# Second-half attention weights made two items ahead, with a smaller DMA descriptor scratch and shared search scratch

## The chip, the cores and the metric

One core of a Trainium2 chip. The metric is the device time of one execution in microseconds; the median of several runs counts.

## What is computed

A two-layer decoder trunk over 512 tokens of 1024 channels, all in float32. Each layer has a mixer (pooling, sliding-window attention with sinks, a gated short convolution, differential attention) and a PEER channel mixer, which fetches 8 x 16 single-neuron experts for each token and so moves nearly all of the kernel's bytes. Cut to what matters here:

```python
def hybrid_layer(x, ...):
    z = rms_norm(x, norm1_g) @ w_in
    y_a = pool_mixer(p_a, w_pool)
    y_b = swa_sink_attention(q_b, k_b, v_b, ...)      # 4 heads, window 128, softmax with a sink
    y_c = short_conv_mixer(h_c, b_c, c_c, conv_w)
    y_d = diff_attention(q_d, k_d, v_d, ..., lam)     # 4 heads, softmax(map 0) - lam * softmax(map 1)
    x = x + concat_head_norm(y_a, y_b, y_c, y_d) @ w_out
    return x + peer_ffn(rms_norm(x, norm2_g), w_query, sub_keys, peer_u, peer_v)

def peer_ffn(xn, w_query, sub_keys, peer_u, peer_v):
    sk = einsum('thcd,ckd->thck', q, sub_keys)        # 8 heads, 2 halves, 128 keys
    top_s, top_i = top_k(sk, 16)                      # key search
    best_s, best_pos = top_k(all 16 x 16 sums, 16)    # expert search
    gate = softmax(best_s)
    h = einsum('thkd,td->thk', peer_u[idx], x)        # gathered rows, 8 x 16 per token
    return einsum('thk,thkd->td', gate * gelu(h), peer_v[idx])
```

## The kernel before

**Halves and two strands.** The 512 tokens are worked in two halves of 256 for each layer, four mixers in all: m = 0 and 1 for layer 0, m = 2 and 3 for layer 1. m = 1 and m = 3 are the second halves. While the experts of half m are fetched and summed (the peer strand), the mixer of half m + 1 runs between (the mixer strand). Each of TensorE, VectorE and ScalarE runs its own order of the two, fixed when the program is built by `interleave`: it steps through 64 chunks of the peer strand and puts between them as many slices of the mixer (each up to a `yield`) as the costs of `work` allow, about one attention slice for a chunk, now and then two or none. TensorE does its slices ahead of the chunk (`slices_first`), VectorE and ScalarE behind it. In a trace, layer 0's second-half attention lies at about 400 to 580 us and layer 1's at about 1755 to 1895.

**A chunk** is four gathers. GpSimd issues each (line 479) into one of 11 slots of `gather`, 128 rows of 8192 B, once TensorE has freed the slot (`s_yc`). VectorE takes the dot products of the four with the tokens (line 1513), ScalarE makes Gelu (1082), four amplitudes (1089) and four diagonals (1097), and TensorE multiplies and adds into `ysum` (810), which frees the slots one by one. On VectorE, behind the dot products, stands the search for the next head, by chunk number modulo 4: the key search (lines 1406 to 1422) at 0, the expert search (1406 to 1444) at 1, nothing at 2, the gate (1480, 1481) at 3. ScalarE has the gate's exponential (1061) at 1. The search's tiles are `cand`, `cand2`, `sc2` and `hot`; VectorE alone uses them.

**An attention item** is one head of one 128-token tile; a mixer has 16 (items 0 to 7 of a second half are window attention, with at most 256 keys, items 8 to 15 differential, 384 and then 512 keys in two maps). An item goes through: scores on TensorE (610), bias and row maximum on VectorE (`attn_bias`, 1242 to 1252), exponential on ScalarE (`attn_exp`, 913 and 917), weights on VectorE (`attn_weights`, 1259 to 1267), transpose on TensorE (619), copy to `pt` on ScalarE (865), product with the values on TensorE (630), copy to `yT` on ScalarE (865). `AHEAD` says how many items hold a place in the score tile `sc`, 4 in first halves and 2 in second ones. Six banks of PSUM are used in turn by all jobs of the mixer (`JOBS`); a job waits until its bank's job of six before is emptied.

In slice a of a second half before the change, TensorE transposes item a, makes the scores of item a + 2 and the output of item a - 1; VectorE does bias(a + 2) and at the slice's end weights(a + 1); ScalarE copies the transposed item and the last output, and at the slice's end makes exp(a + 2). So the weights of item a are ended at the end of VectorE's slice a - 1, one slice ahead of their transpose:

```python
if half and a + ahead < ITEMS:       # ScalarE, end of slice a
    attn_exp(a + ahead)
if half and a + 1 < ITEMS:           # VectorE, end of slice a
    attn_weights(a + 1)
```

The score tile and the SBUF around it leave little room: `dynamic_dma_scratch_size` bytes of every partition are set aside for the descriptors of GpSimd's transfers.

Of the kernel before, what the change touches and what calls it, by code (L numbers as in the profile page):

```python
# [27 lines left out]
P = 128  # L28
HALF = 256
# [4 lines left out]
PAD = 16  # L34
HEADS, TOPK, NKEYS = 8, 16, 128
# [13 lines left out]
NV = 3  # L49
AHEAD = (4, 2)  # L50

# [9 lines left out]
ITEMS = 16  # L61
# [159 lines left out]
def build(nc, x_d, wall_d, small_d, consts_d, g2b_d, late_d, uv_d, out_d):  # L221
# [3 lines left out]
    with ctx:  # L225
        def sb(name, *shape, dt=f32):
            return ctx.enter_context(nc.sbuf_tensor(name, [P, *shape], dt))
# [6 lines left out]
        xnT = sb("xnT", KD, HALF)  # L234
        shared = sb("shared", 16 * HALF + 512)
        zt = shared[:, 0:10 * HALF].rearrange("p (i t) -> p i t", t=HALF)

        sc = [shared[:, 10 * HALF:10 * HALF + 2048].rearrange("p (s m k) -> p s m k", s=n, m=2) for n in AHEAD]
        qT = shared[:, 0:16 * HALF].rearrange("p (i t) -> p i t", t=HALF)
# [19 lines left out]
        pt_all = sb("pt", 1024)  # L259
        pt = [pt_all[:, :].rearrange("p (s k) -> p s k", s=n) for n in AHEAD]  # L260
        ss = sb("ss", 4)
# [11 lines left out]
        top_f = sb("top_f", 2, TOPK)  # L273
        scratch = sb("scratch", 768)
        hot = scratch[:, 0:512].rearrange("p (k a) -> p k a", a=TOPK)
        sc2 = scratch[:, 512:768].rearrange("p (c k) -> p c k", c=2)
        pool_sum = scratch[:, 0:2 * (PAD + HALF)].rearrange("p (i t) -> p i t", i=2)
        cand = sb("cand", TOPK, TOPK)
        cand2 = sb("cand2", TOPK, TOPK)
        best_v = sb("best_v", TOPK)  # L280
# [68 lines left out]
        def bank_of(m, name):  # L349
            return bank[JOB_AT[m, name] % BANKS]  # L350
# [134 lines left out]
        def mixer_pe(pe, m):  # L485
# [136 lines left out]
            def attn_out(a):  # L622
                swa, t, h, k0 = item(m, a)
                ps = start(("o", a))
                done(pe, m, ("t", a))
                col = (h // 2) * 64 if swa else P + h * 64
                rows = slice(64 * (h % 2), 64 * (h % 2) + 64)
                n = t + 1 - k0
                for b in range(n):
                    mm = nc.tensor.matmul(ps[rows, 0:P], vAll[:, k0 + b, col:col + 64],  # L630
                                          ptb[:, a % ahead, b * P:(b + 1) * P], start=b == 0, stop=b == n - 1)
                mm.then_inc(s_ready, 1)
# [195 lines left out]
        def mixer_act(act, m):  # L828
# [103 lines left out]
            def empty_turned(a):  # L932
                swa, t, h, k0 = item(m, a)
                cols = (t + 1 - k0) * P
                empty(("t", a), ptb[:, a % ahead, 0:cols], bank_of(m, ("t", a))[:, 0:cols])

# [6 lines left out]
            tile = [slice(t * P, (t + 1) * P) for t in range(TT)]  # L943
            for a in range(ahead - 1 + half):
                attn_exp(a)
# [5 lines left out]
            for a in range(ITEMS + 1 if m else plan.sums):  # L951
                if a < ITEMS:
                    if half == 0 and a + ahead - 1 < (ITEMS if m else 12):
                        attn_exp(a + ahead - 1)
                    empty_turned(a)
# [9 lines left out]
                if m:  # L965
                    if a == plan.sums:
                        root(("ys", 0), 3 * m + 1)
                    if half and a + ahead < ITEMS:

                        attn_exp(a + ahead)  # L970
                    yield
# [176 lines left out]
        def mixer_dve(dve, m):  # L1148
# [178 lines left out]
            attn_weights(0)  # L1327
            if half == 0:
                attn_weights(1)
            if m:  # L1330
                yield
            for a in range(ITEMS + 1 if m else plan.sums):
# [8 lines left out]
                if a in plan.conv:  # L1341
                    conv_tile(plan.conv.index(a))
                if half and a + 1 < ITEMS:

                    attn_weights(a + 1)
                if m:
# [320 lines left out]
```

## Time and profile before

| | us |
|---|---|
| median of 3 runs | 2914.38 (2913.78 to 2915.91) |
| the profiled execution's own time | 2912.42 |
| its span | 2910.6 |
| VectorE / TensorE matmul / ScalarE / GpSimd busy | 2052.5 / 2077.9 / 1063.6 / 1203.3 |
| bytes moved, mean rate | 1173.27 MB, 403 GB/s |

The busy times of engines and the DMA row run beside each other, so they are not to be summed. What bounds the span is seen in the rate at which the DMA engines move bytes and in the chain that ended last, and, stretch by stretch, in the waits of one engine for another.

### The profile page before, as it was taken

Reading aid. Unit: us, or ns where it says so; the run is one execution under the profiler, and the core shown is the slowest. Engines: PE = TensorE matmul, PEld = TensorE weight load, DVE = VectorE, ACT = ScalarE, POOL = GpSimd, SP = SyncE. Lnnn points to the kernel's source line nnn. Section 1 sums busy time; section 2 is a strip of 40 time slices with the busy share of each in tenths; the row PEclk is TensorE's granted clock in tenths of the full one; section 3 lists DMA queues with packets and bytes.
Section 4 is the critical chain, followed back from the end, with each engine's and each line's share of the span. In section 5 each row is a group of like instructions: output and inputs, shape, how many; then the busy total and the mean of one; then the engine's idle time right before and its main releaser. Section 6 shows DMA issues by size and latency. Waiting matters only on the chain.

```text
span 2910.6 us, 37403 instructions
## 1 busy us (share of the span) xinstructions
PE 2077.9 (71%) x12792; PEld 1031.8 (35%) x12792; DVE 2052.5 (71%) x5222; ACT 1063.6 (37%) x3372; POOL 1203.3 (41%) x1028
## 2 busy tenths in 40 slices
PE   8987887777868776677776877776776556555655
PEld 7644443344434432243442533224343111111111
DVE  3565678976667788866658678976657766677665
ACT  3432445623233456323224345633323222222222
POOL 0043343553344445444343444553444444444443
PEclk9998898888888888798887988888888776877687
DMA  6299999999999999999999999999999999999998
GB/s 236 105 422 420 421 421 397 406 419 419 421 421 420 421 421 414 417 421 421 421 420 382 421 421 421 421 418 421 421 420 418 420 419 417 419 418 416 417 417 333
DMA packets 162175, 1173.27 MB, mean 403 GB/s; under 512 B 17984, under 2 KB 18240, under 8 KB 19904
## 3 DMA queue, kind: packets, MB, share of 16 engines
q0 software_dynamic: 147456, 1073.81, 89.1%
q1 hardware_dynamic: 14528, 97.07, 8.2%
q8 instruction: 101, 1.65, 0.2%
q14 instruction: 90, 0.74, 0.1%
HBM read 1168.71 MB, written 2.10 MB: 402 GB/s over the span
## 4 chain that ended last, share of the span: by engine, by line
DMA 53%; PE 21%; DVE 18%; issue 4%; ACT 4%; POOL 0%; SPq 0%; DVEq 0%; POOLq 0%; ACTq 0%
DMA gather<-experts,idx 53%; PE ysum L810 10%; DVE gather L1513 9%; PE bank L533 7%; ACT amp L1089 2%; ACT diag L1097 1%; PE bank L584 1%; ACT gel L1082 1%; DVE shared L1242 1%; PE bank L610 1%; PE bank L555 1%; PE bank L779 1%; PE ysum L542 0%; DVE scratch L1438 0%; DVE scratch L1442 0%
## 5 line engine op out<-in xcount | busy, mean ns | idle before, releaser
L479 POOL DMA_INDIRECT gather<-experts,idx x1024 | 1203.1, 1175 | 1684.3 <-PE ysum L810 1323.2
L810 PE MATMUL ysum<-gather,diag 64*64 64x512 f32 x8192 | 1242.9, 758 | 717.0 <-ACT diag L1097 715.8
L1513 DVE CUSTOM_DVE_ANT_0 gather<-gather,xc 128x1024 f32<-128x1024 f32 x1024 | 1230.0, 1224 | 685.6 <-DMA gather<-experts,idx 647.6
L810 PEld LDWEIGHTS ysum<-gather,diag 64*64 64x64 f32 x8192 | 362.3, 170 | 1501.5 <-ACT diag L1097 925.9
L1082 ACT ACTIVATE gel<-hdot 128x4 f32<-128x4 f32 x255 | 52.4, 205 | 1588.8 <-DVE hdot L1513 1578.5
L533 PE MATMUL bank<-xnT,w 128*128 128x256 f32 (+1 forms) x2048 | 464.0, 382 | 11.2 <-DVE xnT L1167 11.2
L533 PEld LDWEIGHTS bank<-xnT,w 128*128 128x128 f32 x2048 | 377.8, 193 | 102.2 <-issue 40.8
L1097 ACT ACTIVATE diag<-cc,amp 128x64 f32<-128x64 f32 x1020 | 269.1, 333 | 8.6 <-PE ysum L810 4.4
L1089 ACT ACTIVATE amp<-gel,gate 128x1 f32<-128x1 f32 x1020 | 216.9, 283 | 8.4
L1082 ACT ACT_TABLE_LOAD x109 | 139.8, 1283 | 1.9
L779 PEld LDWEIGHTS bank<-w,yT 128*128 128x128 f32 x768 | 87.3, 192 | 17.4 <-issue 16.6
L779 PE MATMUL bank<-w,yT 128*128 128x128 f32 x768 | 91.3, 278 | 0.0
L1513 DVE DVE_READ_ACCUMULATOR2_ANT hdot<- 128x1 f32 x1024 | 83.4, 81 | 0.0
L1061 ACT ACT_TABLE_LOAD x64 | 82.1, 1283 | 1.1
L865 ACT ACTIVATE shared<-bank 128x256 f32<-128x256 f32 (+1 forms) x108 | 39.1, 365 | 93.8 <-PE bank L533 93.5
L913 ACT ACTIVATE shared<-shared,st 128x256 f32<-128x256 f32 (+3 forms) x96 | 50.6, 528 | 24.7 <-DVE st L1250 14.6
L685 PE MATMUL bank<-late,shared 128*128 128x128 f32 x252 | 40.5, 304 | 22.1 <-ACT shared L865 22.1
L1242 DVE CUSTOM_DVE_ANT_0 shared<-bank,cc 128x256 f32<-128x256 f32 (+3 forms) x96 | 41.2, 453 | 19.5 <-PE bank L610 18.3
L1192 DVE RECIPROCAL sd<-sd 128x256 f32<-128x256 f32 (+1 forms) x12 | 19.4, 1616 | 46.3 <-ACT sd L860 42.7
L685 PEld LDWEIGHTS bank<-late,shared 128*128 128x128 f32 x252 | 33.3, 204 | 48.3 <-issue 26.1
L584 PEld LDWEIGHTS bank<-w,xnT 128*128 128x128 f32 x384 | 44.1, 192 | 5.1 <-issue 4.9
L584 PE MATMUL bank<-w,xnT 128*128 128x128 f32 x384 | 45.3, 277 | 0.0
(151 smaller groups left out, 1486.2 us busy)
## 6 DMA issues: line engine op xcount, KB each, us to landing
w<-weights SPq DMA_DIRECT2D x82, 1024.0 KB
gather<-experts,idx POOLq DMA_INDIRECT x1024
gather<-weights SPq DMA_DIRECT2D x4, 1024.0 KB, 6.9
y_out<-x SPq DMA_DIRECT2D x4, 512.0 KB
x<-x_in SPq DMA_DIRECT2D x2, 512.0 KB, 4.4
g2b<-g_rows SPq DMA_DIRECT2D x2, 512.0 KB, 12.6
x<-x_in SPq DMA_DIRECT2D x1, 1024.0 KB, 13.3
cc<-consts_in SPq DMA_DIRECT2D x1, 856.0 KB, 11.0
```

What stands on the lines that cost most here:

```text
L479: pool.indirect_dma_start(gather[:, n % SLOTS, :], None, uv_d[m // 2], bass.IndirectOffsetOnAxis(ap=idx[:, g % 2, k:k + 1], axis=0)).then_ ...
L533: mm = nc.tensor.matmul(ps[:, tokens], wt[:, d, :], xnT[:, d, tokens], start=d == 0, stop=d == KD - 1)
L584: mm = nc.tensor.matmul(ps[:, t * P:(t + 1) * P], xnT[:, d, t * P:(t + 1) * P], wt[:, d, :], start=d == 0, stop=d == KD - 1)
L685: mm = nc.tensor.matmul(ps[:, k * P:(k + 1) * P], qT[:, hc, t * P:(t + 1) * P], skt[:, k, :], start=True, stop=True)
L779: mm = nc.tensor.matmul(ps[:, t * P:(t + 1) * P], yT[:, c, t * P:(t + 1) * P], wt[:, c, :], start=n == 0, stop=n == 7)
L810: mm = nc.tensor.matmul(ysum[outs, q * 512:(q + 1) * 512], diag[toks, n % NDIAG, :], gather[toks, n % SLOTS, DM + hf * 512:DM + (hf + 1) * ...
L1061: nc.scalar.activation(gate_e[:, :], best_v[:, :], ACT.Exp, bias=neg_best[:, :], accum_out=gate_s[:, 0:1]).then_inc(s_ge, 1)
L1082: nc.scalar.activation(gel[:, c % 2, :], hdot[:, c % 2, :], ACT.Gelu).then_inc(s_gl, 1)
L1089: nc.scalar.activation(amp[:, c % 2, j:j + 1], gel[:, c % 2, j:j + 1], ACT.Copy, scale=gate[:, c // 4 % 2, k:k + 1]).then_inc(s_a, 1)
L1097: nc.scalar.activation(diag[:, n % NDIAG, :], ident64, ACT.Copy, scale=amp[:, c % 2, j:j + 1]).then_inc(s_dg, 1)
L1242: V.tensor_tensor_reduce(out=at[:, s, mp, 0:cols], in0=bank_of(m, ("s", a, mp))[:, 0:cols], in1=bias, scale=1.0, scalar=-BIG, op0=ALU.add, ...
L1513: e = V.tensor_tensor_reduce(out=gather[:, n % SLOTS, 0:DM], in0=gather[:, n % SLOTS, 0:DM], in1=xc[:, :], scale=1.0, scalar=0.0, op0=ALU. ...
```

## The change

`AHEAD` for second halves goes from 2 to 3, with 3 score places of 1024 elements in place of 2, and `shared` grows by 1024 elements (4096 B of each partition). The transposed tile `pt` keeps its two places (`TURNED`). In slice a, VectorE does bias(a + 3) and at its end weights(a + 2); ScalarE does exp(a + 2) at the slice's start, ahead of its copies. Weights 0 and 1 are made before slice 0. Room comes from `cand2`, which now lies in `scratch`, from `sc2`, which moves to the start of `scratch`, from a `scratch` of 544 in place of 768 elements, and from a descriptor scratch of 2048 B in place of 4096.

```diff
-AHEAD = (4, 2)
+AHEAD = (4, 3)
+TURNED = (4, 2)
...
-        shared = sb("shared", 16 * HALF + 512)
+        shared = sb("shared", 16 * HALF + 1536)
...
-        sc = [shared[:, 10 * HALF:10 * HALF + 2048].rearrange("p (s m k) -> p s m k", s=n, m=2) for n in AHEAD]
+        sc = [shared[:, 10 * HALF:10 * HALF + 1024 * (2 + half)].rearrange("p (s m k) -> p s m k", s=n, m=2)
+              for half, n in enumerate(AHEAD)]
...
-        pt = [pt_all[:, :].rearrange("p (s k) -> p s k", s=n) for n in AHEAD]
+        pt = [pt_all[:, :].rearrange("p (s k) -> p s k", s=n) for n in TURNED]
...
-        scratch = sb("scratch", 768)
+        scratch = sb("scratch", 2 * (PAD + HALF))
...
-        sc2 = scratch[:, 512:768].rearrange("p (c k) -> p c k", c=2)
+        sc2 = scratch[:, 0:256].rearrange("p (c k) -> p c k", c=2)
...
-        cand2 = sb("cand2", TOPK, TOPK)
+
+        cand2 = scratch[:, 0:TOPK * TOPK].rearrange("p (a b) -> p a b", a=TOPK)
...
-            for a in range(ahead - 1 + half):
+            for a in range(ahead - 1):
                 attn_exp(a)
...
-                    if half == 0 and a + ahead - 1 < (ITEMS if m else 12):
+                    if a + ahead - 1 < (ITEMS if m else 12):
                         attn_exp(a + ahead - 1)
...
-                    if half and a + ahead < ITEMS:
-
-                        attn_exp(a + ahead)
                     yield
...
             attn_weights(0)
-            if half == 0:
-                attn_weights(1)
+            attn_weights(1)
...
-                if half and a + 1 < ITEMS:
-
-                    attn_weights(a + 1)
+                if half and a + 2 < ITEMS:
+
+                    attn_weights(a + 2)
...
-    nc = bacc.Bacc("TRN2", target_bir_lowering=False, num_devices=1, dynamic_dma_scratch_size=4096)
+    nc = bacc.Bacc("TRN2", target_bir_lowering=False, num_devices=1, dynamic_dma_scratch_size=2048)
```

ScalarE in layer 0's second half, from the Gelu of a chunk of number 2 modulo 4 through slice 12, before (913 is the exponential of item 14, 865 the copies, 860 the root of the output norms):

```order
L1082 ACTIVATE gel<-hdot 128x4
L1089 ACTIVATE amp<-gel,gate 128x1 x4
L1097 ACTIVATE diag<-cc,amp 128x64 x4
L865 ACTIVATE pt<-bank 128x512
L865 ACTIVATE yT<-bank 64x128
L860 ACT_TABLE_LOAD
L860 ACTIVATE sd<-bank,cc 128x256
L913 ACT_TABLE_LOAD
L913 ACTIVATE shared,st<-shared,st 128x512 x2
L1082 ACT_TABLE_LOAD
```

The same place of the changed kernel (its line numbers are 3 higher here):

```order
L1082 ACTIVATE gel<-hdot 128x4
L1089 ACTIVATE amp<-gel,gate 128x1 x4
L1097 ACTIVATE diag<-cc,amp 128x64 x4
L916 ACT_TABLE_LOAD
L916 ACTIVATE shared,st<-shared,st 128x512 x2
L868 ACTIVATE pt<-bank 128x512
L868 ACTIVATE yT<-bank 64x128
L863 ACT_TABLE_LOAD
L863 ACTIVATE sd<-bank,cc 128x256
L1082 ACT_TABLE_LOAD
```

The same item's exponential moved from behind the copies and the root to right behind the diagonals.

VectorE at the next chunk (number 3 modulo 4), from the gate through slice 13, before: bias of item 15, weights of item 14, the root's reciprocal:

```order
L1480 RECIPROCAL gate_s<-gate_s 128x1
L1481 TENSOR_SCALAR gate<-gate_e,gate_s 128x16
L1242 ISA shared,st<-bank,cc 128x512
L1242 ISA st 128x1
L1242 ISA shared,st<-bank,cc 128x512
L1242 ISA st 128x1
L1252 TENSOR_SCALAR st<-st 128x2
L1264 RECIPROCAL st<-st 128x2
L1265 TENSOR_TENSOR st<-st,neg_lam 128x1
L1266 TENSOR_SCALAR shared<-shared,st 128x512
L1267 SCALAR_TENSOR_TENSOR shared<-shared,st 128x512
L1192 RECIPROCAL sd<-sd 128x256
```

In the changed kernel, weights of item 15, whose exponential ScalarE makes in its slice 13 too:

```order
L1479 RECIPROCAL gate_s<-gate_s 128x1
L1480 TENSOR_SCALAR gate<-gate_e,gate_s 128x16
L1264 RECIPROCAL st<-st 128x2
L1265 TENSOR_TENSOR st<-st,neg_lam 128x1
L1266 TENSOR_SCALAR shared<-shared,st 128x512
L1267 SCALAR_TENSOR_TENSOR shared<-shared,st 128x512
L1192 RECIPROCAL sd<-sd 128x256
```

The bias of item 15 moved one slice up, and the weights in this slice are those of the next item.

## Rows read from the trace of the kernel before

**Rows 1.** Page, sections 2 and 3: rate in 40 slices; gather queue

```profile
GB/s 236 105 422 420 421 421 397 406 419 419 421 421 420 421 421 414 417 421 421 421 420 382 421 421 421 421 418 421 421 420 418 420 419 417 419 418 416 417 417 333
...
q0 software_dynamic: 147456, 1073.81, 89.1%
```

**Rows 2.** Page, section 4: shares of the chain that ended last

```profile
DMA 53%; PE 21%; DVE 18%; issue 4%; ACT 4%; POOL 0%; SPq 0%; DVEq 0%; POOLq 0%; ACTq 0%
```

**Rows 3.** Waits, whole span: total us, times, longest us

```profile
POOL gather L479 <- PE ysum L810: 1323.2, 448, 17.9
```

**Rows 4.** Windows: length, busy us (and count) by engine, clock, DMA share, GB/s

```profile
490.00:520.00 30.00, 21.51 (x129) 8.25 (x129) 23.29 (x58) 14.20 (x43) 12.99 (x10) 0.77 0.89 352
550.00:570.00 20.00, 16.16 (x120) 6.64 (x124) 19.34 (x54) 16.80 (x41) 12.54 (x10) 0.91 0.98 378
```

**Rows 5.** Timelines, 486 to 500 us: start, us, instructions [idle before, releaser]

```profile
486.87 1.05 ACT L1097 ACTIVATE diag<-cc,amp 128x64 f32<-128x64 f32 x4
...
492.98 0.62 DVE L1267 SCALAR_TENSOR_TENSOR shared<-shared,st 128x384 f32<-128x384 f32 x1
...
493.74 0.87 PE L619 MATMUL bank<-cc,shared 128*128 128x128 f32 x3 [6.85 <-DVE shared L1267]
...
496.13 1.12 PE L630 MATMUL bank<-pt,vAll 128*64 128x128 f32 x4
...
496.34 0.56 DVE L1242 CUSTOM_DVE_ANT_0 shared<-bank,cc 128x384 f32<-128x384 f32 x1 [2.74 <-PE bank L610]
...
491.46 0.55 DVE L1242 CUSTOM_DVE_ANT_0 shared<-bank,cc 128x384 f32<-128x384 f32 x1
...
497.17 5.52 PE L810 MATMUL ysum<-gather,diag 64*64 64x512 f32 x32
...
499.46 1.15 POOL L479 DMA_INDIRECT gather<-experts,idx  x1 [17.93 <-PE ysum L810]
```

**Rows 6.** Timeline, 548 to 556 us, VectorE and ScalarE

```profile
549.65 1.05 ACT L1097 ACTIVATE diag<-cc,amp 128x64 f32<-128x64 f32 x4
...
549.96 0.16 DVE L1264 RECIPROCAL st<-st 128x2 f32<-128x2 f32 x1
...
550.61 0.57 ACT L865 ACTIVATE pt<-bank 128x512 f32<-128x512 f32 x1
...
553.28 1.28 ACT L913 ACT_TABLE_LOAD   x1
...
555.91 0.19 ACT L913 ACTIVATION_READ_ACCUMULATOR shared<-shared,st 128x1 f32 x1
```

**Rows 7.** Waits in 1820 to 1880 us

```profile
DVE gather L1513 <- DMA gather<-experts,idx: 4.3, 6, 1.3
```

**Rows 8.** DMA from 0 to 592, to 1882 and to 1904 us: packets; issues

```profile
q0 software_dynamic: 23306, 169.79, 69.5%
...
gather<-experts,idx POOLq DMA_INDIRECT x164
...
q0 software_dynamic: 91011, 662.82, 85.0%
...
gather<-experts,idx POOLq DMA_INDIRECT x635
...
q0 software_dynamic: 92281, 672.07, 85.2%
...
gather<-experts,idx POOLq DMA_INDIRECT x643
```

**Rows 9.** Timeline of GpSimd at 591, 1882 and 1904 us

```profile
591.36 1.99 POOL L479 DMA_INDIRECT gather<-experts,idx  x1 [6.03 <-PE ysum L810]
...
1882.05 1.01 POOL L479 DMA_INDIRECT gather<-experts,idx  x1 [5.46 <-PE ysum L810]
...
1904.50 0.94 POOL L479 DMA_INDIRECT gather<-experts,idx  x1 [4.04 <-PE ysum L810]
```

**Rows 10.** GpSimd's gather issue, whole span: ns min/median/max

```profile
L479 POOL DMA_INDIRECT gather<-experts,idx x1024: 932/940/1997, 133.4 to 2887.0; - x171
```

More of the change, by code:

```diff
@@ L630, in attn_out @@
                     mm = nc.tensor.matmul(ps[rows, 0:P], vAll[:, k0 + b, col:col + 64],
-                                          ptb[:, a % ahead, b * P:(b + 1) * P], start=b == 0, stop=b == n - 1)
+                                          ptb[:, a % TURNED[half], b * P:(b + 1) * P], start=b == 0, stop=b == n - 1)
                 mm.then_inc(s_ready, 1)
@@ L934, in empty_turned @@
                 cols = (t + 1 - k0) * P
-                empty(("t", a), ptb[:, a % ahead, 0:cols], bank_of(m, ("t", a))[:, 0:cols])
+                empty(("t", a), ptb[:, a % TURNED[half], 0:cols], bank_of(m, ("t", a))[:, 0:cols])
             def empty_out(a):
```

## The prediction

> **What bounds the kernel now.** First the page's busy rows: no engine is full. The 40 slices say what is: from the third on, the DMA engines move 397 to 422 GB/s, nearly always about 421, apart from 382 in slice 22 and 333 in the last [rows 1]. The software queue, which carries the expert gathers, takes 89.1% of the DMA time. The chain that ended last names the same thing: 53% of it is gathers in flight [rows 2]. So the span is the head, the bytes at 421 GB/s, and the moments when no gather was queued. One gather is 128 x 8192 B, at 421 GB/s an estimated 2.49 us. A change that moves no bytes can change only those moments.
>
> Then who lets the queue run dry. GpSimd waits 1323.2 us for TensorE's chunk products, which free the slots [rows 3]. Most of that is harmless, since gathers issued earlier are still moving. It costs time only where GB/s falls. Over the second-half attention of layer 0 (about 400 to 580 us) two stretches do: 352 GB/s over 490 to 520 and 378 over 550 to 570 [rows 4]. Against 421 that is 30 x 69/421 = 4.9 and 20 x 43/421 = 2.0 us, together 6.9. The same part of layer 1 (1755 to 1895) lies in slices 25 and 26 of the page and just after, all at 418 to 421: nothing to win there.
>
> The 4.9 us is a stall that can be read off [rows 5]. Two attention slices fall into one chunk. ScalarE starts the four diagonals of that chunk at 486.87, so TensorE could soon free slots. But ahead of those products it stands in the second slice's transpose, which waits 6.85 us for the weights that VectorE ends at 493.60. The products start at 497.17, and GpSimd's pause is 17.93 us. VectorE in turn waits 2.74 us for TensorE's scores. The second stretch is another thing: VectorE is busy 19.34 of 20 us [rows 4]. There VectorE is the limit.
>
> **The change, part by part.**
>
> *TensorE.* Weights of item a are now made two slices before its transpose. In the double slice the 6.85 us wait goes. What is late next is the output product of the second slice: its bank was last a score bank, which VectorE's second score pass of the slice frees at about 492.0. From there one output group, 1.1 us, and the chunk products start near 493.4 in place of 497.17: 3.7 us earlier. VectorE's 2.74 us wait goes too, so it ends the double slice about 2.8 us earlier. The other transposes that wait do so ahead of products that then wait for ScalarE's diagonals anyway.
>
> *VectorE and ScalarE: a new wait.* Before, slice a ended with weights(a+1), whose exponentials ScalarE had made a slice earlier. Now it ends with weights(a+2), and ScalarE makes exp(a+2) in the same slice, behind the chunk's Gelu, four amplitudes, four diagonals and a table load. The order listings show both halves of this. Price it in the chunk at 548.6 [rows 6]: ScalarE leaves the diagonals at 550.61. Table load and both exponentials took 553.28 to 556.10, so 2.82. They would end at 553.43. VectorE asks at 549.96: it waits **3.5 us**. Behind it on VectorE stand the four dot products of the next chunk, and behind those Gelu, diagonals, TensorE's products and the slots.
>
> The wait depends on what VectorE does between a chunk's dot products and its attention slice. Where the key or expert search stands there (two chunks in four), ScalarE is done first: no wait. Where nothing or only the gate stands there (the other two), it waits 3.5 in the one and about 3.1 in the other (the same less the gate's 0.34 on VectorE ahead of it), unless a pool or conv tile covers it. Early in both layers' attention these waits fall on time in which VectorE waited for gathers, and are absorbed. The two that count in layer 0 are those of the last slices, at 549 and 557, in the stretch where VectorE is full.
>
> *Layer 0, lag of VectorE against before:* -2.8 after the double slice, -2.4 after a short wait of 0.4 in the next slice, then +3.5 and +3.1, then -1.6, since the last item's weights are already made: **+2.6 us** at 571. It stays there, as VectorE has no gather wait up to 592. How much reaches the DMA depends on the queue. At 592, 164 gathers are issued and 23306/144 = 161.8 taken up [rows 8]; the last of the 164 is only issued at 593.35 [rows 9], when an estimated 0.6 gather, 1.5 us, is left of the rest. So +2.6 - 1.5 = **+1.1 us** of DMA time. The 3.7 us won at 497 are handed back here.
>
> *Layer 1:* from 1820 on four uncovered waits, 3.5, 3.0, 3.5 and 3.1, in sum 13.1. VectorE's own waits for gathers in 1820 to 1880 are 4.3 [rows 7]; they absorb as much, and 8.8 is left. At 1882, 635 issued less 91011/144 = 632.0 leaves 3.0 gathers [rows 8], 7.4 us, less the 1.06 until the issue that starts at 1882.05 has ended [rows 9]: 6.4. So 8.8 - 6.4 = 2.4. The last weights give back 1.7, so 7.1 at 1904, where 643 - 92281/144 = 2.2 gathers are 5.4 us at 1904.0, less 1.44 until the issue at 1904.50 ends [rows 9]: 4.0. So 7.1 - 4.0 = **+3.1 us**, which contains the 2.4.
>
> *Descriptor scratch, 4096 to 2048 B.* A gather is 147456/1024 = 144 packets, 9 on each of 16 engines [rows 1]. No row shows the ring; GpSimd's issue takes 932 to 1997 ns [rows 10]. I cost it at 0: were every issue at the long end of 1997 ns it would still be under 2.49 us. The bound above: if it did add the 1.06 us between median and maximum wherever the queue is nearly empty, some 5 issues in each of the two stretches of rows 4 and two in layer 1, 13 us. Below zero nothing: fewer descriptors make no issue faster.
> [...]
>
> *Scratch aliasing and wider score tile.* Same instructions in VectorE's own order, no added semaphore: 0. A third score group at the start of each second half adds no work, it is moved: VectorE does about 1.8 us more at 402 and less at the end.
>
> **Sum.** Profiled time before 2912.42 + 1.1 + 3.1 = 2916.6. The median of the runs is 1.96 above the profiled run, so **2918.5 us**, +0.14%. A measurement of this kernel tells 0.2% (5.8 us) from no change: this is within it.
>
> **The rivals.**
> - *A, gain and new waits nearly cancel (0.50).* As summed; own range 2914 to 2922.
> - *B, the gap at 490 is closed and the new waits are absorbed (0.15).* For it: VectorE has idle time in most attention chunks. Against: 19.34 of 20 us busy in 550 to 570. Then 4.9 and up to 2.0 us come back: 2914.4 - 6.9 = 2907.5. With the first alone 2909.5.
> - *C, slower: VectorE's wait for the exponentials empties the queue (0.20).* The place is the last four slices of each second half. It decides where fewer than about three gathers (7.5 us) are queued when the lag is 8.8. If one gather less is really usable than I count, both margins shrink by 2.5: 2918.5 + 5 = 2923.5.
> - *D, the change does nothing measurable (0.12).* Everything is hidden by the 11 slots except what it starts with: 2914.4.
> - *E, the smaller ring holds GpSimd back (0.03).* A longer issue or waits for landed gathers; by the bound above 2914.4 + 13 = 2927.
>
> **How the numbers follow.** The number is A's. B and the ends of D and A below it, C and E above. The range 2908 to 2924 leaves out part of B, and E. Faster by over 0.2% (under 2908.6): most of B, 0.13. Slower (above 2920.2): C, E and the upper part of A, 0.29. Within: 0.58.
>
> **What the changed kernel's profile would show.** TensorE's wait for weights near 494 gone, GpSimd's longest pause under 14.5 us, and 490 to 520 above 385 GB/s: the gain. A row in the waits "DVE shared <- ACT shared" (weights waiting for exponentials) with about 30 to 40 us in some 12 times, longest near 3.5 to 4.5: the new wait. 400 to 421 GB/s in the slices after 1860, where before it was 417 to 423: the loss. GpSimd's issue times as before: the ring. It would be wrong if the new wait is far smaller than 3 us, if VectorE catches up because it was waiting for less than I read, or if a gather wait of VectorE hides the lag further than the margins say.

## The result, and the profile after

| | before | after |
|---|---|---|
| median, same chips, 15 runs each (us) | 2914.75 (2912.95 to 2918.51) | 2920.29 (2919.32 to 2923.78) |
| profiled execution, its span | 2912.42, 2910.6 | 2922.27, 2920.5 |

The ratio of after to before is 1.0019, with a 95% interval of 1.0012 to 1.0026: 5.5 us slower, a difference of about the size that the prediction called the least that can be told. The two profiled executions lie 9.9 us apart, more than the medians, since the one of before is below its median and the one of after above its own. What follows compares these two traces, and 1.8 us of the 9.9 is there before any changed instruction matters: the head of other runs of unchanged code varied from -0.6 to +2.4 us as well.

The page of after, its 40 slices of GB/s, the gather queue and the shares of the chain. Against [rows 1], slices 7 to 9 (438 to 657 us) and 26 and 27 (1825 to 1971) are the ones that change most; against [rows 2] DMA has lost three points of the chain:

```profile
GB/s 229 105 421 421 421 421 409 373 410 413 421 421 421 420 421 417 418 421 420 421 421 382 421 421 421 394 403 421 421 421 421 421 421 421 421 417 421 421 417 340
...
q0 software_dynamic: 147456, 1073.81, 88.9%
...
DMA 50%; DVE 19%; PE 19%; ACT 5%; issue 5%; POOL 0%; SPq 0%; DVEq 0%; POOLq 0%; ACTq 0%
```

The waits of after over the whole span (total, times, longest). The first answers to [rows 3]: GpSimd's longest pause is 15.6 in place of 17.9. The other two did not exist before, VectorE's weights waiting for ScalarE's exponentials, 39.7 us in 13 times:

```profile
POOL gather L482 <- PE ysum L813: 1317.8, 450, 15.6
...
DVE st L1264 <- ACT shared L916: 24.1, 7, 4.6
...
DVE st L1259 <- ACT st L920: 15.6, 6, 3.3
```

Windows of after (columns as in [rows 4]). The stretch of the old stall rose from 352 to 374; 550 to 570 fell from 378 to 364, with VectorE busy 11.61 of 20 us where it was 19.34; and stretches that moved 418 to 422 before (520 to 550, 570 to 600, 1860 to 1940) now lose:

```profile
490.00:520.00 30.00, 21.10 (x121) 7.86 (x121) 24.45 (x62) 15.67 (x47) 12.43 (x9) 0.74 0.96 374
520.00:550.00 30.00, 22.55 (x128) 9.57 (x124) 29.00 (x79) 17.78 (x44) 13.57 (x11) 0.83 1.00 401
550.00:570.00 20.00, 12.74 (x88) 5.34 (x88) 11.61 (x25) 15.26 (x36) 7.36 (x8) 0.83 0.95 364
570.00:600.00 30.00, 17.72 (x117) 7.06 (x120) 28.91 (x74) 12.22 (x42) 11.84 (x10) 0.74 0.94 375
...
1860.00:1900.00 40.00, 24.56 (x158) 11.01 (x162) 31.02 (x79) 23.08 (x60) 13.70 (x12) 0.81 0.96 378
1900.00:1940.00 40.00, 25.68 (x199) 9.49 (x192) 38.62 (x87) 17.03 (x50) 24.54 (x20) 0.88 0.97 386
```

To see where the time goes for good, I set against each other the moments at which the n-th gather's last packet landed in the two traces. That is worked out from the packets, it is no view of the profile. Later than before, in us:

| landed by (us, before) | after | exp late (e1) | wait only (e5) |
|---|---|---|---|
| 456, ahead of the double slice | +1.8 | +2.0 | +1.7 |
| 505 | -0.7 | +0.0 | +1.9 |
| 721 | +8.1 | +4.3 | +10.6 |
| 1822 | +7.5 | +2.6 | +9.6 |
| 1985 | +17.4 | +2.8 | +20.6 |
| 2075 | +15.0 | +2.8 | +18.1 |
| 2900 | +9.9 | +2.9 | +13.0 |

So in after 2.5 us were won at the old stall, and then lost with more in layer 0: net +6.3 (8.1 - 1.8). Layer 1 lost 7.5 net (15.0 - 7.5, at 2075). Then 5.1 us came back, nearly all of it from 2250 us on, which nothing in the prediction foresaw. A caution: of the rise between 505 and 721 us a part falls at about 710 us (1.0 in after, 1.8 in e1), and e2, e4 and e8 rise there by 1.3 to 1.7 as well, two of which are the kernel before but for its scratch. At 678 us, ahead of it, after stands at +7.0 and e1 at +2.4. So the change itself lost about 5.2 net in layer 0.

**The old stall.** TensorE in after, 485 to 500 us:

```profile
485.02 0.49 PE L622 MATMUL bank<-cc,shared 128*128 128x128 f32 x3
493.46 2.09 PE L613 MATMUL bank<-kD,shared 32*128 32x384 f32 x4 [7.95 <-ACT pt L868]
495.49 1.11 PE L633 MATMUL bank<-pt,vAll 128*64 128x128 f32 x4
496.53 3.98 PE L813 MATMUL ysum<-gather,diag 64*64 64x512 f32 x24
```

The transpose no longer waits for weights [rows 5]. But TensorE then stands 7.95 us at the next item's score products, whose PSUM bank is emptied by a copy of ScalarE (line 868), and they take their 2.09 us ahead of the output product. That copy is the longest wait, but not what decides. In e1, the run below in which ScalarE makes the exponential behind its copies, the copy ends 0.7 us sooner, and TensorE then waits, between the first and the second of the two score products, for VectorE's first score pass, which starts at 493.81, right behind the index write at 493.69:

```profile
492.78 3.29 PE L613 MATMUL bank<-kD,shared 32*128 32x384 f32 x4 [5.62 <-ACT pt L868]
496.00 1.11 PE L633 MATMUL bank<-pt,vAll 128*64 128x128 f32 x4
```

The chunk products start 3.35 us behind that index write in either run (496.53 and 497.04). So the chain is VectorE's score pass, one score product of about 1.6 us, the output product. VectorE as a whole runs 2.3 us later here than before (the index write ends its search at 493.18 in place of 490.86), so 496.53 stands for 494.2 on the clock of before: 3.0 us earlier than 497.17, not 3.7.

GpSimd's pause there in after:

```profile
498.82 0.94 POOL L482 DMA_INDIRECT gather<-experts,idx  x1 [15.61 <-PE ysum L813]
...
564.82 0.94 POOL L482 DMA_INDIRECT gather<-experts,idx  x1 [7.47 <-PE ysum L813]
...
577.66 0.95 POOL L482 DMA_INDIRECT gather<-experts,idx  x1 [7.53 <-PE ysum L813]
...
598.34 1.69 POOL L482 DMA_INDIRECT gather<-experts,idx  x1 [6.34 <-PE ysum L813]
```

The issue at 577.66 is the costliest of these. It is the 156th gather, which before issues 9.1 us earlier:

```profile
568.52 0.94 POOL L479 DMA_INDIRECT gather<-experts,idx  x1 [0.76 <-PE ysum L810]
```

**The new wait.** VectorE in after, in the two chunks that the prediction priced:

```profile
551.14 0.17 DVE L1252 TENSOR_SCALAR st<-st 128x2 f32<-128x2 f32 x1
554.83 0.17 DVE L1264 RECIPROCAL st<-st 128x2 f32<-128x2 f32 x1 [3.51 <-ACT shared L916]
...
566.06 0.17 DVE L1264 RECIPROCAL st<-st 128x2 f32<-128x2 f32 x1 [4.60 <-ACT shared L916]
...
587.52 0.18 DVE L1443 SCALAR_TENSOR_TENSOR idx<-ij 128x16 uint32<-128x16 f32 x1
```

In [rows 6] the same reciprocal started at 549.96 with nothing ahead of it. The last of these rows, the index write of a search, serves as a mark: in the trace of before it is

```profile
580.86 0.17 DVE L1444 SCALAR_TENSOR_TENSOR idx<-ij 128x16 uint32<-128x16 f32 x1
```

so VectorE is 6.7 us late there, 4.9 us when the 1.8 of the head are taken off. In layer 1 the same mark stands at 1910.18 against 1893.70: 16.5 us, of which 7.5 were there before the layer's attention, so 9.0. (VectorE itself was 8.8 us late at the search before the attention's last part, 1824.25 against 1815.45; by that mark the lag added is 7.7.)

### The profile page after: what moved, and what is told of

It reads as the page before. It is cut to its first block, busy times and chain, and to the rows that moved or that the text cites. A ratio compares the mean times of both kernels' runs of the same rounds, so it can differ in the third digit from the quotient of the medians.

```text
span 2920.5 us, 37399 instructions
## 1 busy us (share of the span) xinstructions
PE 2088.0 (71%) x12792; PEld 1034.9 (35%) x12792; DVE 2051.6 (70%) x5222; ACT 1062.5 (36%) x3372; POOL 1210.1 (41%) x1028
## 4 chain that ended last, share of the span: by engine, by line
DMA 50%; DVE 19%; PE 19%; ACT 5%; issue 5%; POOL 0%; SPq 0%; DVEq 0%; POOLq 0%; ACTq 0%
DMA gather<-experts,idx 50%; DVE gather L1512 10%; PE ysum L813 9%; PE bank L536 6%; ACT amp L1089 2%; ACT diag L1097 2%; PE bank L587 1%; ACT gel L1082 1%; DVE shared L1242 1%; DVE scratch L1407 1%; DVE scratch L1441 0%; DVE scratch L1437 0%; DVE ij L1442 0%; PE ysum L545 0%; PE bank L558 0%
## 5 line engine op out<-in xcount | busy, mean ns | idle before, releaser
L782 PEld LDWEIGHTS bank<-w,yT 128*128 128x128 f32 x768 | 87.3, 192 | 18.1 <-issue 17.0
L916 ACT ACTIVATE shared<-shared,st 128x256 f32<-128x256 f32 (+3 forms) x96 | 50.5, 527 | 10.3 <-DVE st L1250 8.7
```

What stands on the lines that cost most here:

```text
L782: mm = nc.tensor.matmul(ps[:, t * P:(t + 1) * P], yT[:, c, t * P:(t + 1) * P], wt[:, c, :], start=n == 0, stop=n == 7)
```

## The experiments

Two theories stood after the result. **W**: the whole loss is the new wait, that ScalarE's exponential of an item is made in the slice at whose end VectorE wants it. **P**: it is the new order of the work (weights two ahead, a third score group early), which would cost the same with the exponential out of the way. The ring and the shared scratch were to be cleared beside them. All ratios are to runs of the kernel before on the same chip; the runs were made on different chips, so medians of two runs compare less well than their ratios.

| run | median (us) | ratio to before, 95% interval |
|---|---|---|
| e1_exp_late | 2913.3 | 0.9996 (0.9987 to 1.0005) |
| e2_one_ahead | 2914.52 | 1.0001 (0.9992 to 1.0010) |
| e3_ring_half | 2914.99 | 1.0001 (0.9992 to 1.0011) |
| e4_alias_only | 2915.14 | 1.0001 (0.9992 to 1.0011) |
| e5_wait_only | 2926.09 | 1.0041 (1.0027 to 1.0054) |
| e6_late_layer0 | 2916.88 | 1.0005 (0.9996 to 1.0014) |
| e7_late_spread | 2916.88 | 1.0014 (1.0005 to 1.0023) |
| e8_ring_1024 | 2914.74 | 1.0002 (0.9993 to 1.0011) |
| e9_drain | 2916.47 | 1.0011 (1.0002 to 1.0020) |
| e10_spread_layer0 | 2914.48 | 1.0004 (0.9995 to 1.0013) |
| e11_spread13 | 2912.74 | 0.9991 (0.9982 to 1.0000) |

### e1: the changed kernel without the wait

Weights stay two ahead; ScalarE makes the exponential of item a+3 at the end of slice a, so it lies ready a slice earlier.

```diff
-            for a in range(ahead - 1):
+            for a in range(ahead - 1 + half):
...
-                    if a + ahead - 1 < (ITEMS if m else 12):
+                    if half == 0 and a + ahead - 1 < (ITEMS if m else 12):
...
+                    if half and a + ahead < ITEMS:
+                        attn_exp(a + ahead)
```

> The changed kernel with one difference: ScalarE makes exp(a + 3) at the end of its slice a, so VectorE's weights(a + 2) find exponentials that are a slice old. Theory W (VectorE waits for same-slice exponentials, which hands back the gain): the rows of VectorE waiting for exponentials, 39.7 us in 13 times in the changed kernel, shrink under 8 us; the lag of the gathers against the kernel before, which rises by 8 us in layer 0 between 505 and 720 us and by 7.5 us in layer 1 between 1840 and 1970 us, stays under 2 us in both; the gain of 2.5 us at 500 us stays; about 2908 to 2913 us, faster than the kernel before by 2 to 6 us. Theory P (having three items in flight costs by itself, through TensorE's order, the banks or one more score tile): the lags stay at 5 us or more in both places, about 2920 us.

Measured: 2913.3, 7.0 us below after and level with before; theory W had said 2 to 6 us faster than before, and a lag under 2 us in layer 0, and neither came. Both waits for exponentials are gone from its list, and layer 1 loses nothing. Its windows:

```profile
490.00:520.00 30.00, 21.84 (x117) 7.90 (x121) 24.35 (x64) 15.69 (x47) 11.86 (x9) 0.73 0.95 372
520.00:550.00 30.00, 22.76 (x136) 9.55 (x125) 28.98 (x77) 18.85 (x47) 14.31 (x12) 0.83 1.00 401
550.00:570.00 20.00, 14.87 (x114) 6.19 (x116) 19.44 (x52) 14.02 (x41) 11.90 (x9) 0.91 0.97 365
570.00:600.00 30.00, 19.24 (x150) 7.92 (x143) 24.03 (x51) 13.78 (x39) 15.92 (x15) 0.89 1.01 421
1860.00:1900.00 40.00, 28.16 (x201) 12.88 (x199) 34.52 (x87) 20.06 (x57) 19.30 (x18) 0.90 1.01 421
1900.00:1940.00 40.00, 23.02 (x140) 7.74 (x144) 31.93 (x73) 15.93 (x47) 17.64 (x15) 0.76 1.01 420
```

570 to 600 and 1860 to 1940 are back at 420 to 421. That is W. But 520 to 570 stays as low as in after: without any wait for exponentials, 4.3 us are lost between 505 and 721 us, after 1.9 were won; 1.7 of them come back by 1822. As said above, about 1.8 of the 4.3 fall at 710 us, where unchanged code shows them too, so about 2.3 belong to this kernel. P is right about something smaller: the new order gives the gain back by itself, in layer 0 only.

### e2: weights one ahead again, the rest of the change kept

```diff
-            attn_weights(1)
+            if half == 0:
+                attn_weights(1)
...
-                if half and a + 2 < ITEMS:
+                if half and a + 1 < ITEMS:
...
-                    attn_weights(a + 2)
+                    attn_weights(a + 1)
```

> The changed kernel with the weights made one item ahead, as before the change: in slice a VectorE makes weights(a + 1), from exponentials that ScalarE made early in slice a - 1. Theory W: no wait for exponentials (under 5 us), so no lag of 8 and 7.5 us, but TensorE's wait for weights near 494 us is back (near 7 us) and with it the dip at 490 to 520 us: like the kernel before, 2912 to 2918 us. Theory P: 2920 us or more, since three items in flight stay and the gain at 500 us goes.

Measured: 2914.52, no difference from before. TensorE's waits for weights are back (9.2 us in 3 times, longest 6.8) and 490 to 520 moves 345 GB/s. Beside e1 it says what two ahead is worth by itself: 1.2 us between the medians, which the intervals don't tell from nothing. It has the third score group early as well, and loses only 0.6 us between 505 and 678 us, so that group alone is not what takes e1's gain.

### e3, e4, e8: the ring and the shared scratch

```diff
-... dynamic_dma_scratch_size=4096)
+... dynamic_dma_scratch_size=2048)
```

(e3, in the kernel before; e8 has 1024 in its place; e4 has only the lines of the change on `scratch`, `sc2` and `cand2`.)

> The kernel before with only the descriptor scratch halved, 4096 to 2048 B. If the ring is large enough for all 11 slots (my term of 0): 2914.75 within 2 us, GpSimd's issues 932/940/2000 ns as before. Rival R (the smaller ring, or the addresses that it moves, is what made the last 600 us of the changed kernel move 420 GB/s in place of 416 to 418, worth 4 to 5 us): about 2910 us, and the rate from 2250 to 2830 us is 420. Rival E (the ring holds GpSimd back): over 2918 us and longer issues.

> The kernel before with only the second candidate copy put into the scratch tile, the key search's copy moved to its start, and the scratch tile cut to 544. If aliasing is free, as I costed it: 2914.75 within 2 us, and the search's instructions keep their durations. Rival: the copy in one tile with its neighbours makes VectorE wait or moves addresses so that the search or the gathers get slower or faster by 3 us or more; the rate from 2250 to 2830 us tells if the faster tail of the changed kernel comes from here.

> The kernel before with a descriptor scratch of 1024 B, a quarter. [...] If scratch size says nothing: no difference in any row.

Measured: none of the three moves the time, and 2250 to 2830 us stays at 417 to 418 GB/s in each, so what after regained there did not come from them. At 2048 B the issue's median is 940 ns, as in [rows 10]. At a quarter of the room of before it is not. GpSimd is busy 1332.2 us in place of 1203.3 and its own gaps between issues ("issue") are 252 us more, and its wait for TensorE shrinks by as much, 373 us:

```profile
L479 POOL DMA_INDIRECT gather<-experts,idx x1024: 932/1187/2000, 133.0 to 2888.8; - x171
...
  PE ysum L810: 950.5, 394
  issue: 413.6, 582
```

At the end of an issue, that gather included, at most 7.8 gathers are issued and not yet taken up in before and in e3, by the packets in their traces, and at most 6.2 in e8. So at 1024 B fewer gathers are queued at most, and the time is 2914.74 all the same. How many gathers a scratch of a given size holds was not shown.

### e5: the wait alone, in the kernel before

Here weights stay one ahead, and the exponential of item a+1 is made in slice a, whose end wants it.

```diff
-            for a in range(ahead - 1 + half):
+            for a in range(1 if half else ahead - 1):
...
-                    if half == 0 and a + ahead - 1 < (ITEMS if m else 12):
+                    if a + ahead - 1 < (ITEMS if m else 12):
...
-                    if half and a + ahead < ITEMS:
-
-                        attn_exp(a + ahead)
```

> The kernel before, its two places and one-ahead weights kept, with only ScalarE's exponential moved: exp(a + 1) at the start of slice a, where weights(a + 1) ask for it in the same slice, in place of the end of slice a - 1. Theory W: the new wait alone costs what the change cost or more, since nothing is won at 494 us: 2919 to 2926 us, VectorE waiting 30 to 45 us for exponentials, lags of 4 us or more in both layers. Theory P or a cost of the room made for three places: within 2 us of 2914.55.

Measured: 12 us slower, with nothing else of the change in the kernel. Its windows lose in the places of after, and its list of waits has the same two rows (line numbers 3 lower):

```profile
550.00:570.00 20.00, 14.55 (x97) 6.42 (x96) 12.99 (x31) 15.34 (x36) 6.89 (x8) 0.91 0.94 365
570.00:600.00 30.00, 15.87 (x106) 6.68 (x108) 28.14 (x72) 14.41 (x41) 10.70 (x9) 0.80 0.93 346
1860.00:1900.00 40.00, 25.29 (x158) 11.07 (x162) 32.44 (x83) 23.26 (x59) 13.71 (x12) 0.81 0.99 400
1900.00:1940.00 40.00, 27.70 (x200) 10.03 (x192) 37.01 (x86) 21.01 (x58) 22.20 (x19) 0.85 0.92 348
```

```profile
DVE st L1261 <- ACT shared L913: 22.4, 9, 3.5
...
DVE st L1256 <- ACT st L917: 16.3, 7, 3.3
```

The wait is not only enough to slow the kernel, it costs more here (12 us) than in after (7). What differs is that TensorE also waits for the weights here, 25.0 us in 14 times, and not at all in after; that this makes the difference is likely and not tested by itself. W is shown from both sides: the loss goes with the wait, and comes with it.

### e6: the exponential late in layer 0 alone

The edit is that of e1 with `m == 1` in place of `half`.

> The changed kernel with the exponentials at the end of the slice in layer 0's second half alone (m = 1); layer 1's (m = 3) is as changed. The two halves' shares of the loss of 7 us between the changed kernel (2920.3) and the one with both late (2913.3). By the lag curve of the changed kernel's trace each layer costs about the same, so 2916 to 2918 us, with a rise of the lag only between 1840 and 1970 us. By my prediction's sum (1.1 and 3.1 us) layer 1 holds three quarters of it: 2918 to 2919 us. Theory of one place only (layer 0 holds it all): 2913 us.

Measured: 2916.88, midway. Gathers are 1.4 us later through layer 0 (to 721) and 7.4 us through layer 1, where the wait stays (st L1266 <- ACT shared L916: 17.7 us, 5 times, longest 4.6), and 1860 to 1940 moves 369 and 395 GB/s. By the medians the wait costs 3.6 us in layer 1 (e6 less e1) and 3.4 in layer 0 (after less e6), by the ratios 2.6 and 4.1: both layers have a share, and how large each is the intervals (0.9 parts in a thousand, 2.6 us, either way) don't tell.

### e9: a stall put in ahead of the last quarter

Runs with a stall in layer 1 (after, e5, e6) regained 4 to 5 us from 2250 us on, runs without one (before, e1 to e4, e8) did not. To see whether the stall itself does it, GpSimd's wait at one gather of the kernel before asks for six gathers more to be done than its slot needs (the expectation's "six chunks" should read six gathers).

```diff
-                            pool.wait_ge(s_yc, n - SLOTS + 1)
+                            pool.wait_ge(s_yc, n - 4 if n == 768 else n - SLOTS + 1)
```

> The kernel before with one edit: at the 768th gather, ahead of the last half, GpSimd's wait asks for a chunk that is six chunks later than the buffers need, so that the queue of gathers runs empty once, for some 10 us (the six missing chunks in hand cost about 6 x 2.0 us minus what lies beside them). It tests why runs with a stall in layer 1 get 4 to 5 us back in the last stretch. If any stall brings it back (a queue that has run dry once moves at 420 to 421 GB/s behind it instead of 418), the landings are 8 to 12 us late just behind gather 768 and only 4 to 7 us late at the end, ratio 1.0015 to 1.0025, and the stretch 2250:2830 shows 420 or more. The rival: what is lost stays lost, 418 GB/s stays, and the time is 2922 to 2926, ratio 1.003 to 1.004.

Measured: GpSimd pauses 14.15 us, and the windows of before and of this run then differ in the whole stretch behind it. This run:

```profile
2255.30 0.94 POOL L479 DMA_INDIRECT gather<-experts,idx  x1 [14.15 <-PE ysum L810]
```

```profile
2240.00:2270.00 30.00, 13.62 (x88) 3.76 (x80) 17.40 (x32) 9.87 (x30) 12.58 (x12) 0.77 0.72 285
...
2290.00:2830.00 540.00, 305.59 (x1716) 86.72 (x1719) 377.66 (x904) 148.41 (x540) 247.52 (x214) 0.74 1.01 421
```

before:

```profile
2250.00:2830.00 580.00, 330.56 (x1868) 93.84 (x1860) 406.42 (x971) 158.60 (x573) 262.87 (x230) 0.75 1.01 418
```

Against the kernel before the landings are 9.3 us later at gather 800 (with the 0.2 that was there ahead of the stall taken off), 7.9 at 896 and 2.9 at the end: 6.4 us come back, and the median is only 2.2 us above before. (From 2290 us on, as in the window of this run, before moves 418 as well.) The expectation's first theory holds in kind: 418 became 421 and most of the loss came back, more than it said (4 to 7 us late at the end, ratio 1.0015 or more). That lateness alone does it is spoken against by e10, whose trace goes into this stretch 5 us late without a stall near it, and ends 4.7 late at 418. Behind this one stall the queue moved 421 GB/s from 2290 to 2830 us, in place of 418. In the last stretch of the kernel before, 1.9 gathers on average were outstanding at the end of an issue, that one not counted; in the runs with a stall (after, e5 to e7, e9) 2.9 to 3.6, falling slowly, in after from 3.6 (2290 to 2450 us) to 2.5 (2620 to 2830).

### e7, e10, e11: where the surplus of layer 0 falls

These start from e1 and try to keep the gain at 490. The planner's cost of a later slice, 12, is raised to 15 in both second halves (e7), to 15 in layer 0's alone (e10), to 13 in layer 0's alone (e11).

```diff
-    ... + [12 if half else 10] * (ITEMS - 7)
+    ... + [15 if half else 10] * (ITEMS - 7)
```

> The kernel of the first run (exponentials at the slice's end, weights two ahead) with the planner's cost of the later attention slices of second halves raised from 12 to 15, so that they are spread over more chunks. Theory V (what is left of the layer 0 loss is that VectorE is full from 520 to 570 us): the rates of 350 to 400 GB/s between 490 and 570 us rise to 415 or more, and the time falls by 3 to 6 us, to 2908 to 2911 us. Rival: what is pushed back (output and query projections) then stalls in its turn, or the double slice moves and stays: 2913 us or more.

> The changed kernel with the exponential of the item three ahead at the end of its slice (as in the run that had it late everywhere), and with the planner's cost of a later slice raised from 12 to 15 in layer 0's second half alone. In the run that had this cost in both layers, layer 0's stretches 490 to 570 us moved 418 to 421 GB/s and the loss appeared at 2070 to 2090 us, in layer 1. If the two layers are independent, this run keeps the first and has no loss at 2070: 4 to 5 us less than late everywhere (2913.3), so about 2909 to 2911, ratio 0.9980 to 0.9990 against before, and it beats both kernels. The rival: items that end later in layer 0 push work into the following projections, and what is gained at 490 to 570 is lost between 600 and 830 us: 2913 to 2915, ratio 0.9995 to 1.0003.

> The changed kernel with the exponential of the item three ahead at the end of its slice, and the planner's cost of a later slice in layer 0's second half at 13, between the changed kernel's 12 and the 15 of the run before, where the loss at 490 to 570 us had only moved to 410 to 450 us. If the loss is one fixed surplus of work on TensorE and VectorE that must fall somewhere in the second half of layer 0, the stretches 410:450 and 490:570 together lose 5 to 9 us of DMA time again, at whichever place, and the ratio is 0.9990 to 1.0005. If instead 15 had merely put too many projection steps ahead, 13 leaves both stretches above 410 GB/s, the loss is under 3 us and the ratio 0.9975 to 0.9990: a version that beats both kernels.

e7: 490 to 570 us moves 418 to 421, as its theory V said, but the loss is now at 270 to 380 (407 GB/s), at 410 to 450 (381) and at 2050 to 2100 (352), and the time is the rival's. e10: no loss at 2050 any more, 407 again in 270 to 380, and 357 in 410 to 450, where TensorE is busy 40 of 40 us. Its median is where the rival of its expectation had it, though at another place than the rival named. e10, then e11:

```profile
410.00:450.00 40.00, 40.00 (x244) 23.26 (x246) 31.42 (x94) 24.40 (x66) 18.94 (x16) 0.96 0.88 357
450.00:490.00 40.00, 34.32 (x201) 17.58 (x197) 34.84 (x103) 23.83 (x68) 15.57 (x13) 0.89 1.01 421
```

```profile
410.00:450.00 40.00, 32.94 (x192) 19.71 (x192) 34.04 (x109) 24.07 (x70) 15.95 (x12) 0.91 1.01 421
450.00:490.00 40.00, 34.27 (x225) 17.75 (x227) 34.87 (x99) 24.78 (x69) 20.81 (x16) 0.95 1.00 413
...
550.00:570.00 20.00, 18.01 (x140) 8.15 (x132) 18.35 (x46) 6.15 (x24) 14.40 (x12) 0.90 0.88 351
```

e11 loses 0.8 us at 450 to 490 and 3.3 at 550 to 570, in place of the 6.9 of before. Against its own head its gathers are 2.3 to 4.2 us early from 505 to 678 us and 1.6 at the end. Neither side of its expectation holds whole: about 4 us are lost in place of 5 to 9 or under 3. It is the best of all: 2912.74, 1.8 us under before (interval 0.9982 to 1.0000, so hardly told from no change) and 7.5 under after.

## Why the prediction came out as it did

The forecast was 2918.5 and the median is 2920.29: inside the range and above its centre, at the edge between rivals A and C. The mechanism was the right one. Several sizes were off, and that the sum came so close is in part luck, as said below. The range of 16 us also holds a run without any change.

- **TensorE's wait for weights goes:** right. "The chunk products start near 493.4": 494.2 on the clock of before. What was named as next is a score pass of VectorE, and that is right in kind. But it is the first of the two, and what it releases is not the output product: a score product of the next item, about 1.6 us, stands ahead of that one, and the sum left it out. GpSimd's pause is 15.6, not under 14.5, and 490 to 520 moves 374, not above 385.
- **"VectorE is 2.8 us earlier, then -2.4":** right at the double slice (its second weights end 0.64 us earlier in a trace that runs 1.8 to 2.3 late), but the gain is gone by 544, where the weights stand 1.26 us later than before, which is -0.5 with the head taken off. In the next slice VectorE waits 4.68 us for TensorE's scores, where it had waited 3.24 before. This term was mis-sized by 1.9 us, and e1, without the new wait, shows that it does not come back.
- **The new wait, 3.5 and about 3.1 us; 30 to 40 us in some 12 times, longest 3.5 to 4.5:** 3.51 and 4.60; 39.7 us in 13 times, longest 4.6. The second is longer than said because the last slices have no score passes ahead of it: VectorE asks earlier and waits more. What the prediction booked as given back at the end is in part waited away.
- **VectorE's lag:** +2.6 in layer 0, measured 4.9 at the mark; 7.1 in layer 1, measured 9.0. Of the latter 1.9, 1.5 lie in the waits, 14.6 us in place of 13.1; the gather waits of [rows 7] were absorbed, as said.
- **The margins of the queue, 1.5 and 4.0:** this is the step that failed most. The landings are 6.3 us later through layer 0 (5.2 up to 678 us), more than VectorE's 4.9, and 7.5 through layer 1 for a lag of 9.0. Two things were wrong with them.

  First, the place. The lag was set against the queue at 592 us, behind the last weights, where it has already shrunk. But the queue runs dry where the lag is largest: the weights at 566.06 are a slice whose weights start at 557.87 in before, so 8.2 us late, 6.4 with the head taken off, and the 156th gather is issued 9.1 us late, 7.3 with the head off. The prediction's own terms give 4.2 there (-2.4 + 3.5 + 3.1), which is less than the cover there: counted as in [rows 8], before still has 2.2 gathers outstanding when that issue has ended, an estimated 5.6 us. In after hardly anything is left: 155 gathers less 22297/144 = 154.8 at 577.6 us, and 0.04 by the end of the issue. In layer 1 the queue is first near empty at the issue of 1866.30, ahead of both places that were looked at.

  Second, the restart. In the two attentions of after six gathers found under 0.25 gather outstanding when their issue had ended (564.82, 577.66, 598.34, 1866.30, 1900.32, 1920.99). Their last packets landed 4.0 to 4.5 us behind that end, and those of the two such gathers of before (499.46, 551.43) 4.1 and 4.4, where 2.49 was counted. A margin counted up to the end of an issue is therefore an estimated 1.5 to 2.0 us too long, 0.6 to 0.8 gather: most of what rival C named, one gather less usable.

  The count itself did hold. From the view of the DMA queues of after, from 0 to 557.4 us, packets taken up and gathers issued:

```profile
q0 software_dynamic: 21285, 155.08, 67.6%
...
gather<-experts,idx POOLq DMA_INDIRECT x151
```

and the windows behind it:

```profile
557.00:561.00 4.00, 0.00 (x0) 0.00 (x0) 4.00 (x7) 1.64 (x2) 0.35 (x1) 0.92 0.96 352
561.00:565.00 4.00, 2.47 (x12) 0.80 (x16) 0.43 (x4) 3.79 (x11) 0.18 (x1) 0.50 1.00 418
565.00:569.00 4.00, 4.00 (x28) 1.30 (x20) 2.83 (x5) 2.95 (x7) 2.63 (x3) 0.72 0.83 301
```

151 less 21285/144 = 147.8 is 3.2 gathers outstanding, 7.9 us of cover, to 565.3; the next issue ends at 565.76, with 0.14 gather left, and 301 GB/s around it is the restart. The 352 ahead of it, with three gathers outstanding, is not new: before moves 334 and 352 in 553 to 561, part of the loss that [rows 4] show there.
- **What came back at the end (5.1 us)** was no term of the sum. Predicted, in both layers, 1.1 + 3.1 = 4.2. Measured between the traces 6.3 + 7.5 = 13.8, less 5.1, and less 0.6 between the layers: 8.1, and 5.5 between the medians. So 9.6 us more than forecast were lost in the two layers, and 5.7 came back that were not in the sum at all. That the number was close is in part the luck of these two, and in part that the medians lie nearer together than the traces.
- **Ring and scratch at 0:** right, shown by e3 (2914.99, issues of 940 ns in the median) and e4 (2915.14), both 1.0001 of before. The term was my estimate from the issue times [rows 10]; how many gathers a scratch holds no run shows. E falls; the bound of 13 us was far too wide, since even e8's longer issues (1187 ns in the median) left the time at 1.0002 of before.
- **B and D** fall with the ratio. B's reason against it fits: at 550 to 570 VectorE, busy 19.34 of 20 us [rows 4], had no slack to absorb the wait. The rate after 1860 us was put at 400 to 421 GB/s and is 378 and 386.
- **The profiled run against the median:** +1.96 was used. It was -2.0 in the pair of after, within the scatter of runs.

Not settled: why gathers land later in e1 again behind 505 us (4.3 us up to 721, 2.3 up to 678), where nothing waits for exponentials. e11 shows that the planner's cost moves most of it, so it is likely placement of work; which instruction carries it was not found. And why the queue of e9 moved 421 GB/s behind its stall in place of 418: the run shows that it did, not how.

## What to carry to other kernels

When a producer and its consumer are both moved by one slice, look at which of them moved further: here the consumer's lead over its own input went from a slice to nothing, and cost what the lead over the next engine had won. Making the input earlier as well (e1) took 7 us back for four lines. When a lag is set against a queue's cover, do it at every issue of the stretch and above all where the lag is largest, not at its end, and add what a restart from an empty queue costs (here an estimated 1.5 to 2.0 us). And follow a stall to the end of the program: what it costs at its place is an upper figure.

## What the runs showed of the hardware

- A gather of 1 MiB whose issue ended with under 0.25 gather outstanding landed 4.0 to 4.5 us behind the end of its issue, in before and in after, where the median time from one landing to the next is 2.49 us in 2300 to 2800 us of both.
- With 3.2 gathers outstanding by count, behind a queue that had nearly run dry (0.45 gather at the end of the issue at 552.69), the DMA engines moved 352 GB/s over 557 to 561 us of after and then 418. The median packet of 8 KB took 309 ns in 557 to 561 us and 313 in 2300 to 2800 us, but the slowest twentieth took 566 ns or more there, against 321 or more. Which engines these were the trace doesn't say.
- One stall of 14.15 us cost 9.3 us of landings, and 6.4 of them came back over the next 600 us or so, at 421 GB/s in place of 418 (one run, e9).
- A descriptor scratch of 1024 B in place of 4096 (e8) lengthened GpSimd's median issue from 940 to 1187 ns and left the time where it was (2914.74); at most 6.2 gathers were then outstanding at the end of an issue, 7.8 before.
